# Reordering the software pipeline of a gated delta-rule stage: the inverse's first product ahead of the input transposes, two other pieces of work later

### Which function is being tuned?

```python
gc = jnp.cumsum(g, axis=-1)
decay = jnp.exp(jnp.where(tril, gc[..., :, None] - gc[..., None, :], -jnp.inf))
kb = k * beta[..., None]
M = jnp.einsum('bhid,bhjd->bhij', kb, k) * jnp.where(strict, decay, 0.0)
rhs = jnp.concatenate([v * beta[..., None], kb * jnp.exp(gc)[..., None]], axis=-1)
uw = lax.linalg.triangular_solve(M + jnp.eye(L, dtype=F32), rhs, left_side=True, lower=True, unit_diagonal=True)
u, w = uw[..., :DV_A], uw[..., DV_A:]
v_new = u - jnp.einsum('bhld,bhde->bhle', w, S)
attn = jnp.einsum('bhid,bhjd->bhij', q, k) * decay
o = jnp.einsum('bhld,bhde->bhle', q * jnp.exp(gc)[..., None], S) + jnp.einsum('bhij,bhje->bhie', attn, v_new)
S_new = S * jnp.exp(gl)[..., None] + jnp.einsum('bhld,bhle->bhde', k * jnp.exp(gl - gc)[..., None], v_new)
```

### What was edited?

Four edits, all in `delta`:

1. PE's step begins with `X_first(b, 0)`, then `columns(a)`, then `TU_first(b, 0)`, and `chunk(t, 0)` comes after these. Before, it was `columns(a)`, `X_first(b, 0)`, `chunk(t, 0)`, `TU_first(b, 0)`.
2. The semaphore `wTc` is gone; `X_first(b, 0)` waits for `wuc`, the second of the two copies of `solved`.
3. ACT's `decays(a)` moves from behind `normed(a)` to just ahead of `qk_columns(a)`, so behind `out_squares(t)` and `first(b, 1)`.
4. DVE's `inner(a)` moves behind `first(b, 2)`, and `within(a)` is now its last instruction. The order was `inner`, `first(b, 2)`, `within`, `pairs`; it is now `first(b, 2)`, `inner` with `within`, `pairs`.

```diff
             def solved(c):
                 act.wait_ge(R["wu"], c + 1)
                 since(act, R["vn"], 2 * c)
-                act.copy(flat(wT[:, :, :]), BX[:, :]).then_inc(R["wTc"], 1)
+                act.copy(flat(wT[:, :, :]), BX[:, :])
                 act.copy(flat(u[:, :, :]), BO[:, :]).then_inc(R["wuc"], 1)
...
                 if valid(a):
                     normed(a)
-                    decays(a)
                 if valid(t):
                     out_squares(t)
                 if valid(b):
                     first(b, 1)
                 if valid(a):
+                    decays(a)
                     qk_columns(a)
...
-                    since(pe, R["wTc"], b - 1)
+                    since(pe, R["wuc"], b - 1)
...
                 a, b, c = t + 3, t + 2, t + 1
+                if valid(b):
+                    X_first(b, 0)
                 if valid(a):
                     columns(a)
                 if valid(b):
-                    X_first(b, 0)
+                    TU_first(b, 0)
                 if valid(t):
                     chunk(t, 0)
-                if valid(b):
-                    TU_first(b, 0)
                 if valid(c):
                     X_second(c, 3)
...
                 v.then_inc(R["M"], 1)
-
-            def within(a):
                 dve.tensor_tensor(A[:, a % 4, :, :], heads(A0), Em[:, :, :], ALU.mult).then_inc(R["A"], 1)
...
                 if valid(a):
                     grown(a)
-                if valid(a):
-                    inner(a)
                 if valid(b):
                     first(b, 2)
                 if valid(a):
-                    within(a)
+                    inner(a)
                     pairs(a)
```

More of the change, by code:

```diff
@@ L565, in delta @@
         pe_names = "qkvT qkT kk MTt X1 X2 TU1 TU2 wu wS kv o_ps oTt gates lows"
-        act_names = "ss qkn vb ex qkTc MTc K1 K2 wTc wuc osq oTc e8 ln expd gcTc"
+        act_names = "ss qkn vb ex qkTc MTc K1 K2 wuc osq oTc e8 ln expd gcTc"
         dve_names = "ssm kbd DE qe M A T0 U0 C1 C2 vn S osm og x8 u8 g tl batch init"
```

### What does the profiler show before the change?

The page is one execution under the profiler, slowest core; times in us unless marked ns, Lnnn a source line. Parts: engine busy times, 40 slices in busy tenths (PEclk is TensorE's granted clock), DMA queues, the critical chain, the costliest instruction groups (busy, mean ns, idle before and its releaser), DMA issues. The chain is left out here.

```text
span 4290.9 us, 59679 instructions
## 1 busy us (share of the span) xinstructions
PE 3981.1 (93%) x23109; PEld 2783.1 (65%) x23109; DVE 1808.3 (42%) x4545; ACT 1356.3 (32%) x3492; POOL 162.7 (4%) x188
## 2 busy tenths in 40 slices
PE   7899999969999788999998879899999999979999
PEld 1677777748999535666663434477777777667776
DVE  0333433435555335555553322222212112189996
ACT  0111111125555226555551300022222111145553
POOL 1000000010110000000000000000000000000000
PEclk9899999979999889999999889899999999989999
DMA  9111111151110100000001062311111111143343
GB/s 365 38 59 41 41 62 41 40 91 52 60 53 21 49 30 29 22 15 15 8 8 35 16 237 103 115 69 59 68 54 68 64 69 69 78 158 146 131 154 106
DMA packets 112768, 315.64 MB, mean 74 GB/s; under 512 B 34644, under 2 KB 50840, under 8 KB 106328
## 3 DMA queue, kind: packets, MB, share of 16 engines
q1 hardware_dynamic: 109832, 287.38, 19.1%
q0 software_dynamic: 2768, 25.96, 1.7%
HBM read 203.57 MB, written 109.73 MB: 73 GB/s over the span
## 5 line engine op out<-in xcount | busy, mean ns | idle before, releaser
L1861 PE MATMUL e_p<-e_hT,w_ahead 128*128 128x128 f32 x3264 | 410.6, 276 | 5.6 <-DMA e_w<-w_in_o 5.6
L1861 PEld LDWEIGHTS e_p<-e_hT,w_ahead 128*128 128x128 f32 x3264 | 389.2, 193 | 13.6 <-issue 13.6
L465 PE MATMUL a_p<-w_even,a_hT 128*128 128x512 f32 (+2 forms) x1088 | 391.8, 521 | 0.0
L453 PEld LDWEIGHTS a_p<-a_hT,w_even 128*128 128x128 f32 x3264 | 367.5, 193 | 26.5 <-ACT a_z L438 19.7
L453 PE MATMUL a_p<-a_hT,w_even 128*128 128x128 f32 x3264 | 370.6, 276 | 12.9 <-ACT a_z L438 11.3
L465 PEld LDWEIGHTS a_p<-w_even,a_hT 128*128 128x128 f32 x1088 | 205.4, 190 | 174.1 <-issue 122.0
L1406 PE MATMUL q_sps<-kT,q_qT 96*128 96x512 f32 (+3 forms) x640 | 267.9, 550 | 20.2 <-ACT q_qT L1485 18.5
L1565 DVE TENSOR_REDUCE q_mx<-q_sps 128x1 f32<-128x512 f32 (+4 forms) x320 | 181.5, 583 | 247.6 <-PE q_sps L1406 246.7
L1727 PE MATMUL c_b<-c_w,c_oc 128*128 128x512 f32 x544 | 240.3, 603 | 20.4 <-DMA c_w<-w_out_e 9.2
L2234 PE MATMUL h_b<-h_w,h_oT 128*128 128x512 f32 x544 | 250.4, 595 | 0.0
L1820 ACT ACTIVATE e_r<-e_p 128x512 f32<-128x512 f32 x68 | 40.6, 597 | 525.2 <-PE e_p L1867 304.0
(11 more groups left out here) (398 smaller groups left out, 6355.6 us busy)
## 6 DMA issues: line engine op xcount, KB each, us to landing
scr_qkg<-e_r SPq DMA_DIRECT2D x68, 512.0 KB, 2.6
h_rq<-scr_qkg SPq DMA_DIRECT2D x17, 2048.0 KB, 10.5
wa<-w_ada SPq DMA_DIRECT2D x16, 1536.0 KB, 12.4
scr_iz<-e_r SPq DMA_DIRECT2D x34, 512.0 KB, 2.6
scr_qkv<-a_cv SPq DMA_DIRECT2D x17, 768.0 KB, 3.2
d_sc<-scr_qkv SPq DMA_DIRECT2D x17, 768.0 KB, 4.4
w_even<-w_in_e POOLq DMA_DIRECT2D x8, 1620.0 KB, 35.1
w_ahead<-w_in_o POOLq DMA_DIRECT2D x6, 2048.0 KB, 18.9
```

Of the source, the lines that this page charges most:

```text
L453: mm = pe.matmul(bank[g][:, (c % 4) * P:(c % 4 + 1) * P], w[:, k, c * P:(c + 1) * P], hT[:, p, k, :], start=k == 0, stop=k == KD - 1)
L465: mm = pe.matmul(dst[:, 0:b - a], hT[:, p, k, :], w[:, k, a:b], start=k == 0, stop=k == KD - 1)
L1861: mm = pe.matmul(bank[n % 4][:, c * P:(c + 1) * P], w[k][:, a:a + P], hT[:, p, k, :], start=k == 0, stop=k == KD - 1)
```

### How fast was the old version?

| | |
|---|---|
| time before, median of 3 runs | 4292.63 us (4287.07 to 4296.27) |
| the profiled execution's own time | 4292.63 us |
| its span in the profile | 4290.9 us |
| `delta`, roughly | from 930 to 1450 us of the span |
| granted TensorE clock over the span | 0.968 |

### What happened to the run time?

Slower: a run takes 2.3% more time than it did.

The change made the kernel slower: a median of 4388.51 us (4385.12 to 4391.8, 4 runs) against 4291.23 us (4 runs) of the kernel before. The ratio is 1.0226, with a 95% interval of 1.0208 to 1.0244. The forecast was 4379 us, with 4369 to 4395 as its own range.

A forecast was written before the change was run, and what follows sets the result against it. PE's queue was taken to bound the kernel, any wait there lengthening it. The median 4292.6 plus stalls of 75.7 and clock falls of 10.5 gave 4378.8, so 4379 us, with its own range 4369 to 4395.

The forecast's parts named there:

- Term 1: Head of the step, edits 1 and 2: PE stands still until ACT's copy of u is done, 1.32 us.
- Term 2: Ahead of `TU_second(c, 3)`: DVE's `new_values` waits for `chunk`, so `exponents` and the level 3 masked copy come late, 0.65 us.
- Term 3: Ahead of `products`, edit 3: three exponentials before ACT's copies of qkT lengthen PE's wait by 1.56 us.
- Term 4: At `M_columns`, edit 4: M comes 1.58 us later behind the level 2 masked copy, 0.11 given back, so 1.47 us.
- Their sum: A full step grows by 1.32 + 0.65 + 1.56 + 1.47 = 5.00 us, to 32.63; 14 of these make 70.0.
- rival 3: Part of the stalls coincide: a step grows by only 2.5 to 3.9 us, giving 4328 to 4347; chance 0.11.
- The clock: PE's holes in `delta` lower its clock in half of the 14 steps, 1.5 us each: 10.5 us, bounds 0 and 42.
- Rival 1: The stalls in `delta` as summed, but no falling clock: 4292.6 + 75.7 = 4368 us; chance 0.2.
- rival 2: The clock falls twice in each step of `delta`: 4292.6 + 75.7 + 42 = 4410 us; chance 0.12.
- Rivals 4 and 5: In `delta`: no measurable change, 4293 us, chance 0.03; faster, as ACT reaches the qkT copies earlier, 4282 us, chance 0.04.
- The ends of the stage: Steps -2 and -1, with edits 3 and 4, add 4.5 us; step 14, with edit 1 alone, adds 1.2.
- a sign of being wrong: Step length in `delta`: the forecast is wrong if the step is under 31.5 or over 34.2 us.

The follow-up runs named there:

- the experiment with the exponents first: Kernel before with edits 1 and 2, and DVE's `exponents(a)` moved ahead of `roots(a)` and `new_values(t, 0)`: 4312.73 us against 4289.94, ratio 1.0053.
- the kernel with the hole filled: Changed kernel with eight identity products in PE's queue ahead of its wait for qkT: 4360.54 us against 4288.3 of the kernel before, ratio 1.0165.
- the kernel with `decays` late: Kernel before with edit 3 alone, ACT's `decays(a)` just ahead of `qk_columns(a)`: 4325.57 us against 4288.3, ratio 1.0084.

### Why was the prediction right, and where it was off?

- **What bounds the stage.** Right: PE's queue. Every hole that the edits put into it came out as time, and none was covered.
- **Term 1, 1.32 us.** Right, a little small. The copy of u releases PE 1.41 us after `solve` has issued (1223.85 - 1218.86 = 4.99, less 32 matmuls at 0.112; the bracket reads 1.25, since the last matmul is still draining), and 0.03 comes back in the order behind it: 1.38.
- **Term 2, 0.65 us.** Right in size: `TU_second(c, 3)` comes 1198.39 - 1195.68 = 2.71 after its X, where it was 2.07, so 0.64. The path was right for 0.54 of it, which the experiment with the exponents first takes away; the other 0.1 lies ahead of `into_state`, which the prediction didn't have, so that the size fits as well as it does is in part luck.
- **Term 3, 1.56 us.** Right: 1.55 alone, and 1.93 us of wait where 1.94 was forecast.
- **Term 4, 1.47 us.** 1.38 alone, so 0.09 too large. The hole is 1.39. `M_columns` came 1122.13 - 1116.46 = 5.67 behind `products` where 5.70 was forecast, and the groups behind it gave back 0.17 instead of 0.11.
- **Their sum, 5.00 us a step.** 4.96, by the kernel with the hole filled. That the four terms add was the step on which rival 3 hung; it is out.
- **The clock.** This was the term that missed. That a hole could lower the clock was right, how often was a guess, and it was too low: I took one fall of 1.5 us in half of the 14 steps, 10.5 us. The price is 1.63. I had set 16 matmuls at full pace at 1.89, which is a group with a wait at its head; `solve` takes 1197.94 - 1196.15 = 1.79. The profiled execution has the fall in all 14 steps, so 22.8. By the medians the clock cost 4388.51 - 4291.23 = 97.3 less the 72.2 of the kernel with the hole filled, so 25 us. Rival 1, no falling clock, is out, and so is rival 2, a second fall in each step: the other holes, up to 1.39 us, never caused one in a full step. Rivals 4 and 5, no change and faster, fell with the terms.
- **The ends of the stage, 5.7 us.** 7.9 in the profile. The clock fell in the filling steps too, which I had not priced there: the first pair behind the hole of 2.82 us in step -2, at 979.99, took 0.80 us.
- **What the profile would show.** The waits of 1.1 to 1.3, 0.5, 1.9 and 1.4 us are where they were said to be, with the named releasers. But the step of 34.22 us lies just past 34.2, which I had named as a sign of being wrong, and this sign tells rightly where the forecast failed: the clock fell in every step.

In the time, errors partly made up for one another. The forecast was 9.7 us low: the clock 14.5 us too low (25 against 10.5), the stalls 3.5 too high (72.2 against 75.7), the start 1.4 too high (4291.23 against 4292.6). The timeline after shows how the clock comes in: 1.93 us of idle time, and then pairs of 0.64 us. The Trainium skill's page "TensorE: Matmul & The Clock Gate", in "A second HAM failure mode: psum-queue depth-cycling", tells of short idle times between groups of matmuls that let the clock swing between its two rates; the trace agrees for the hole of 1.93 us, and not for those up to 1.48 us of the full steps. The row that I weighed against it, full pace behind 1.69 us, told of one place only.

What stays open is what decides whether a hole lowers the clock: the same 1.92 us did in 11 steps and not in the other 3 of the kernel with `decays` late, and 2.81 us did not in its step -2. In the changed kernel, too, the fall isn't tied to a fixed place behind the hole. In the first of these rows, of the first full step, the pair that is no longer at full pace starts 1.44 us behind the first matmul of `products`, and in the second, of the last full step, 0.32 us (these start at 1039.98 and 1484.85), though hole and step are the same:

```profile
1041.42 0.59 PE L792 MATMUL d_b<-d_qkT 128*128 128x128 f32 x2
...
1485.17 0.61 PE L793 MATMUL d_b<-d_qkT 128*128 128x128 f32 x2
```

So something beside the hole sets the moment. No run here moved a hole in time with everything else kept.

### What carries over to other kernels?

In a stage whose bounding engine has no idle time, a piece of work on another engine is free only in the place where that engine waits anyway; move it ahead of something that the bounding engine waits for, and its whole length is added. Walk through the queues of all engines from the moved instruction on: the waits found that way added up to within 1% here, the one that came back to PE by way of DVE among them. Then look at how long the holes on TensorE become, the longest above all, because one can cost most of its length a second time through the clock. Whether it does in a given step couldn't be foretold here, so put it into the range. Filling such a hole, even in part and with useless matmuls, gave that cost back.

### What did the runs show of the hardware?

A single recurring hole of 1.92 us was enough to send TensorE to the half rate of 1.2 GHz for some matmuls behind it, at 1.62 to 1.63 us each time, while four holes of 1.48, 1.39, 1.25 and 0.47 us in each step left it at 2.4 GHz throughout the full steps of the profiled execution. Length was not all: a hole of 2.81 us left the clock up once, and one of 1.26 with one of 0.82 eight matmuls later was followed by slow ones. PE's share of busy time did not tell the cases apart: 93.5% of the same stretch with falls, 86.0% and 88.4% without. The slow matmuls began from 1.44 to 0.32 us behind the first matmul after the hole in the changed kernel.
